# Second layer: the keys' scales made in one piece behind the convolution's last tile, and entry waits at single banks

**Profiler page.** One profiled execution on the slowest core, in us unless ns is written; L12 is line 12 of the kernel. 1 busy time (PEld: TensorE's weight loads), 2 busy tenths in 40 slices (PEclk: granted clock), 3 DMA queues, 4 the chain that ended last, 5 costly groups with the idle time before them and its releaser, 6 DMA issues. The chain is left out here.

```text
span 1901.3 us, 35056 instructions
## 1 busy us (share of the span) xinstructions
PE 1816.6 (96%) x14372; PEld 1440.1 (76%) x14372; DVE 1151.7 (61%) x2295; ACT 634.1 (33%) x1466; POOL 128.0 (7%) x122
## 2 busy tenths in 40 slices
PE   6999999999998999999999999998989998999997
PEld 2447777886667868888888878787765666999997
DVE  2654676433787454445543377676858878866765
ACT  4121223633552031111100043565255777122210
POOL 0000232000000100000000000001211111000000
PEclk9999999999999999999999999999989999999999
DMA  7433201134401212222222231122225201335442
GB/s 301 177 116 138 87 23 45 68 133 177 157 4 45 100 67 89 89 89 89 89 78 83 88 112 67 67 68 89 90 94 184 83 2 68 134 134 178 156 166 101
DMA packets 28174, 195.99 MB, mean 103 GB/s; under 512 B 3020, under 2 KB 4301, under 8 KB 5870
## 3 DMA queue, kind: packets, MB, share of 16 engines
q1 hardware_dynamic: 27970, 193.61, 28.7%
q10 hardware_dynamic: 44, 0.14, 0.0%
HBM read 192.69 MB, written 1.05 MB: 102 GB/s over the span
## 5 line engine op out<-in xcount | busy, mean ns | idle before, releaser
L1940 ACT ACTIVATE ws_sb<-psum 128x256 f32<-128x256 f32 (+4 forms) x446 | 187.1, 421 | 860.6 <-PE psum L915 827.2
L915 PE MATMUL psum<-arena_sb,ws_sb 128*128 128x256 f32 (+3 forms) x2208 | 380.3, 325 | 6.6 <-ACT ws_sb L1940 4.9
L915 PEld LDWEIGHTS psum<-arena_sb,ws_sb 128*128 128x128 f32 (+1 forms) x2208 | 318.1, 184 | 47.4 <-issue 13.3
L915 PE MATMUL psum<-hT_sb,ring_sb 128*128 128x256 f32 (+3 forms) x1344 | 327.5, 391 | 4.2 <-ACT ws_sb L1940 2.4
L915 PEld LDWEIGHTS psum<-hT_sb,ring_sb 128*128 128x128 f32 (+1 forms) x1344 | 229.7, 190 | 83.5 <-issue 59.5
L2585 DVE TENSOR_TENSOR ws_sb<-ws_sb,psum 128x256 f32<-128x256 f32 (+2 forms) x310 | 121.2, 400 | 193.1 <-ACT ws_sb L1940 91.2
L915 PE MATMUL psum<-arena_sb,ring_sb 128*128 128x256 f32 (+1 forms) x1168 | 213.8, 333 | 3.0 <-ACT arena_sb L1940 1.7
L915 PEld LDWEIGHTS psum<-arena_sb,ring_sb 128*128 128x128 f32 x1168 | 183.3, 191 | 22.1 <-DVE ws_sb L2585 2.4
L2585 DVE TENSOR_TENSOR ws_sb<-ring_sb 128x512 f32<-128x512 f32 (+1 forms) x166 | 116.4, 701 | 121.2 <-PE psum L915 72.6
L915 PE MATMUL psum<-ring_sb,hT_sb 128*128 128x256 f32 (+4 forms) x1024 | 168.4, 347 | 0.1
L915 PEld LDWEIGHTS psum<-ring_sb,hT_sb 128*128 128x128 f32 (+1 forms) x1024 | 135.9, 173 | 36.7 <-issue 16.0
(11 more groups left out here) (217 smaller groups left out, 2268.5 us busy)
## 6 DMA issues: line engine op xcount, KB each, us to landing
ring_sb<-w SPq DMA_DIRECT2D x146, 1024.0 KB, 4.9
hT_sb<-w SPq DMA_DIRECT2D x16, 1024.0 KB, 4.9
arena_sb<-w SPq DMA_DIRECT2D x8, 1024.0 KB, 18.3
ring_sb<-w SPq DMA_DIRECT2D x8, 768.0 KB, 4.4
xT_sb<-x SPq DMA_DIRECT2D x2, 2048.0 KB, 9.8
const_sb<-consts SPq DMA_DIRECT2D x1, 2048.0 KB, 10.2
y<-xT_sb SPq DMA_DIRECT2D x1, 1024.0 KB, 4.8
ring_sb<-w SPq DMA_DIRECT2D x2, 256.0 KB, 4.0
```

Of the source, the lines that this page charges most:

```text
L915: return nc.tensor.matmul(o, l, r, start=start, stop=stop, **kw)
L1940: return nc.scalar.activation(o, i, func, **kw)
```

**Timings so far.**

| what | value |
|---|---|
| time, median of 3 | 1904.36 us (1899.97 to 1906.71) |
| profiled execution, its own time | 1903.08 us |
| its span | 1901.3 us |
| TensorE (PE) busy | 1816.6 us, 96% |
| VectorE (DVE) busy | 1151.7 us, 61% |
| ScalarE (ACT) busy | 634.1 us, 33% |
| GpSimd (POOL) busy | 128.0 us, 7% |

**Task.**

```python
def l2_normalize(x):
    return x * lax.rsqrt(jnp.sum(x * x, axis=-1, keepdims=True) + EPS)

qkv = jax.nn.silu(centred_conv(qkv, conv_w)).astype(f32)
q, k, v = split_cols(qkv, (GDN_KEY, GDN_KEY, GDN_VAL))
q = jnp.repeat(l2_normalize(q.reshape(b, t, GDN_QK_HEADS, GDN_DK)) * GDN_DK ** -0.5, rep, axis=2)
k = jnp.repeat(l2_normalize(k.reshape(b, t, GDN_QK_HEADS, GDN_DK)), rep, axis=2)
v = v.reshape(b, t, GDN_V_HEADS, GDN_DV)
```

**Patch.** The two calls of `l2_scales` for the keys leave the loop; one call behind the last tile makes all eight heads' inverse roots at once, on a tile twice as wide. The eight multiplications on VectorE move behind its last taps. The entry wait of unit 4 is split: each of p1, p2 and p7, and p1 of unit 5, waits only for the plain tile in the bank that it writes, and the near and far banks of the stage change places.

```diff
-KEYS_SCALED = {22 + i: i for i in range(8)}
...
-        SEVEN_BANKS = {"qkv": ((0, 2), 1, 3), ...
+        SEVEN_BANKS = {"qkv": ((0, 2), 3, 1), ...
...
                 if first < end:
-                    for g in range(max(first - 2, 0), first):
-                        for f in range(2):
-                            drained(pe, out_of(stage, g, f))
                     sevens(stage, turned)
...
+                def emptied(bank):
+                    if stage in CONVS:
+                        for g in range(max(first - 2, 0), first):
+                            for f in range(2):
+                                if out_of(stage, g, f) % 4 == bank:
+                                    drained(pe, out_of(stage, g, f))
+
                 def p1(j):
                     block_ready(unit_weights(stage, j)[0])
+                    if j <= first + 1:
+                        emptied(common(j))
...
                 def p2(j):
                     if j > first:
                         pe.wait_ge(U["adds"], ADD["near", stage, j - 1])
+                    if j == first:
+                        emptied(near_bank)
...
                 def p7(j):
...
+                    if j == first:
+                        emptied(far_bank)
...
                 def besides(t):                       # ScalarE
...
-                    if stage == "qkv" and t in (19, 23):
-                        l2_scales(t - 19)
...
                     turned_copied(n_tiles - 2)
                     turned_copied(n_tiles - 1)
+                    l2_scales(0)
...
-                act.wait_ge(S["l2_ln"], first + 4 if first < 8 else 16)
-                r = rs_k[:, first * T:(first + 4) * T] if first < 8 else rs_q
+                act.wait_ge(S["l2_ln"], first + 8)
+                r = rs_k if first < 8 else rs_q
...
             def l2_scaled(i):
-                dve.wait_ge(S["l2_rs"], 1 + i // 4)
+                dve.wait_ge(S["l2_rs"], 1)
...
-                    if stage == "qkv" and t in KEYS_SCALED:
-                        l2_scaled(KEYS_SCALED[t])
...
                 if stage == "xbc":
                     evac(info["tiles"] - 2)
                     evac(info["tiles"] - 1)
+                else:
+                    for i in range(8):
+                        l2_scaled(i)
...
                 pool.wait_ge(S["l2_mul"], 8)
-                pool.wait_ge(S["l2_rs"], 3)
+                pool.wait_ge(S["l2_rs"], 2)
```

More of the change, by code:

```diff
@@ L626, in backbone @@
         SEVEN_HOMES = {"qkv": QKV, "qk0": HEAD, "v0": HEAD, "r0": HEAD, "up0": (sides, UP_SUMS, UP_COPIES), "up1": (sides, UP_SUMS, UP_COPIES)}
-        SEVEN_BANKS = {"qkv": ((0, 2), 1, 3), "qk0": ((2, 0), 1, 3), "v0": ((0, 2), 3, 1), "r0": ((0, 2), 3, 1), "up0": ((4, 6), 5, 7), "up1": ((4, 6), 5, 7)}
+        SEVEN_BANKS = {"qkv": ((0, 2), 3, 1), "qk0": ((2, 0), 1, 3), "v0": ((0, 2), 3, 1), "r0": ((0, 2), 3, 1), "up0": ((4, 6), 5, 7), "up1": ((4, 6), 5, 7)}
         LATENTS_ONLY = {"qkv": 0, "qk0": 0, "v0": 0, "r0": 0, "up0": 0, "up1": 1}
```

**Effect.** The kernel needs nearly the same time, 0.26% more.

| | before | after |
|---|---|---|
| median | 1903.68 us, 12 runs (1899.97 to 1908.48) | 1909.52 us, 12 runs (1904.52 to 1911.45) |
| ratio | | 1.0026, 95% interval 1.0017 to 1.0035 |
| profiled execution, its own time | 1903.08 us | 1909.92 us |
| its span | 1901.3 us | 1908.1 us |

A forecast was written before the change was run, and what follows sets the result against it. TensorE was taken to set the pace inside the convolution, and everything behind the last tile to wait for the scales. Loop -9, entry -1.3 and tail +13 summed to +2.7 us; forecast 1906.5 us, between 1900 and 1914.

The forecast's parts named there:

- What the loop gives back: Convolution loop: two units with four heads' scales lose about 4.3 us each; with 0.5 us beside them, 9 us come back.
- after-effect: Convolution loop: 0.5 us put beside the two units' losses of about 4.3 us each.
- The entry: Stage entry: p1 and p2 start at once, p6 still needs ScalarE's copy of p1; 1.3 of 2.43 us come back.
- The tail: Behind the last tile: load, two activations, eight products, some 14.5 us; items and VectorE's elimination end 13 us later.
- GpSimd's masks: Start of the next stage's items: GpSimd's work, which held TensorE before, is now ready earlier; no size given.
- The rival: Tail: masks made ahead and a later TensorE wait absorb 5 us, time 1899 us; no chance of its own given.

**Why the prediction was right.**

The prediction was 1906.5 us, between 1900 and 1914, with "the same" as the likeliest outcome (chance 0.68, slower 0.24); measured are 1909.52 us and a ratio of 1.0026 (1.0017 to 1.0035), a small loss that is clear of the noise. The main cause of the loss: the inverse roots of the keys and the eight multiplications by them (the keys' scales) cost 8.7 us as long as they were made inside the convolution, and cost 13.6 us behind it. With the scales moved alone the kernel was 0.36% slower than before (0.24 to 0.48%), with them left out altogether 0.49% faster (0.37 to 0.62%).

1. *What the loop gives back.* Forecast: two units of the convolution (two tiles each) lose 4.3 us each to ScalarE, and 0.5 us of after-effect, 9 us. Measured: 4.42 and 4.31 us, 8.73 us, and no after-effect: the unit between the two took 14.68 us before and after. The way to the number was right: compare a unit with the scales to one without, not the length of the wait. TensorE's two waits for ScalarE came to 4.92 us; the other 3.81 us are the same products running slower, at a granted clock of 0.97 on average over the loop before (0.59 from 1226 to 1230 us) and of 1.00 after.
2. *That the gain lasts.* With no keys' scales at all the trace was 9.8 us shorter up to the end of the loop, the rest of the stage unchanged to 0.02 us, and the kernel took 1893.33 us against 1902.98. Nothing further on took it back: TensorE's later wait for the elimination (VectorE's next long step), 5.3 us, is in both traces and simply moves.
3. *The entry.* Forecast: 1.3 of the 2.43 us that TensorE waited ahead of the first unit come back, not all, since of the unit's seven products p6 needs ScalarE's copy of p1, and that copy stands behind the last plain tiles in ScalarE's program. Measured 1.11 us: the wait moved from p1 to p6 and shrank to 1.32 us.
4. *The tail.* Forecast: behind the last tile a serial chain of a table load, two activations and eight multiplications, some 14.5 us, and a next stage that starts from its end, 13 us later. Measured 14.5 us for the chain (the activations 3.71 and 3.62 us for an estimate of 3.8, the eight multiplications 5.77 us), and 13.64 us to VectorE's first transpose of the elimination. With the multiplications alone left out this tail was 5.02 us shorter, so they are in the chain and nearly nothing of them is hidden. That 13 us came so near is partly luck. TensorE's wait ahead of the first product grew by 13.20 us, from 2.33 us for GpSimd's masks, which were ready early after the change as forecast, to 15.53 us; two further terms that the forecast did not price, shorter waits behind it (1.49 us less) and slower products at half the clock until about 1332.5 us (1.93 us more), nearly cancelled.
5. *The sum.* Forecast -9 - 1.3 + 13 = +2.7 us, which on the recorded median of 1904.36 us is 1907.1 us and not quite the 1906.5 that was named; by the same terms, measured, -8.73 - 1.11 + 13.64 = +3.8 us, and +3.55 us to the end of the span. The rival was a tail of which 5 us are absorbed. Its price of 1899 us does not follow from the sum, by which it would be about 1902 us; and it did not come: of the tail 0.25 us were gone by the end of the span.
6. *What is not explained.* The medians differ by 5.8 us, the ratio is 4.9 us, and the trace accounts for 3.6 to 3.8 us from the stage on. For five kernels (the change and the four with parts of it) the time by the ratio stands between 1.5 us below and 1.4 us above what the trace shows from the stage on, and the change is the highest of them. In the profiled pair 3.25 us arose ahead of every changed instruction, 2.6 us of them at 456 to 468 us, at a granted clock that stayed low for longer. Over seven traces besides the first of the kernel before, all of programs that are the same up to there but for one small multiplication in two of them, the shift ahead of the stage lay between -2.2 and +3.7 us. Whether a part of the loss belongs to this build is open; 3.8 us lies inside the interval of the measured ratio, so none need be.

**What to carry to other kernels.**

Work on ScalarE that stalls a pipelined loop costs what the unit's period grows by, which the timeline shows directly (19.10 against 14.68 us), and moving it out gave that much back. But at the border between these two stages each engine waits for the next, so the moved work cost nearly its whole serial length. Before moving, put both sums side by side: here 8.7 us in the loop, where two stretches of 6.5 us on ScalarE cost 4.4 and 4.3 us, the rest being hidden behind queued products, against 13.6 us behind it for a chain of 14.5 us. Whether TensorE could have been given other work there, such as the rest of the z projection that comes later in its program, was not tried. Compare stages from mark to mark: two traces of one kernel stood 2.2 us apart before the stage began, nearly as much as the effect that was sought.

**What the runs showed of the hardware.**

- A wait of the same length costs TensorE differently from execution to execution. At the entry 2.43 us were followed by sixteen products in 3.69 us at a clock of 1.00, and in another execution of the same kernel 2.42 us by 5.38 us at 0.65. The second half of the keys' scales cost 4.3 us in the kernel before and 3.2 us in the one with the entry waits split alone, in which the clock stayed at 1.00 behind it. The Trainium skill ("TensorE: Matmul & The Clock Gate", Part 1) says that the throttled state is the default and that activity releases it; the levels in these traces agree (1.00 in the busy loop after, 0.50 behind 15.5 us of idleness), and whether a short wait was followed by the lower one varied here.
- After 15.5 us without products the clock was 0.50 and stayed there until about 1332.5 us, although TensorE was busy again from 1327 us on.
- Doubling an activation's width saved little: 3.71 us for 4096 elements against 2.00 us for each of two with 2048, 0.3 us in all. With that and the two table loads of 1.28 us that fall away ScalarE's busy time went from 634.1 to 630.6 us; the time of the kernel went the other way.
